# K/V projection of the prompt issued two tiles ahead of its attention, with a second buffer for the transposed input

## Chip, cores and metric

One Trainium2 chip, all 8 cores, each with its own share of the work and no communication between them. The metric is the device time in microseconds (us) of the slowest core; lower is better. The profile is of core 5, the slowest core of one profiled execution.

## What is computed

One layer of a streaming encoder over four prompt streams of 4096 frames (1024 wide) and 32 running streams of 32 new frames each. The reference, cut:

```python
xn = rms_norm(x, g_pre_mix)
x_lru, gate, c_q, c_kv, k_r = split(xn @ w_in)          # 512, 512, 256, 128, 32 columns
xc, conv_new = causal_conv(x_lru, conv0, conv_w, conv_b)
h, h_last = rglru(xc, h0, ...)                          # gated linear recurrence over time
y_lru = h * gelu(gate)
q = rms_norm(c_q, g_q) @ w_uq;  q_rope = apply_rope(q[..., 64:])
ckv_new = rms_norm(c_kv, g_kv); krope_new = apply_rope(k_r)
q_lat = q_nope @ w_uk                                   # 8 heads, latent width 128
o_lat = softmax(mask(q_lat ckv' + q_rope krope') * scale) ckv
mix = concat(y_lru, o_lat w_uv) @ w_out
x = x + rms_norm(mix, g_post_mix)
hid = relu(rms_norm(x, g_pre_mlp) @ w_up)
x = x + rms_norm(square(hid) @ w_down, g_post_mlp)
```

The mask lets a frame see all chunks of 64 frames up to its own. Besides x, the new K/V entries, the last state and the last three convolution inputs are outputs.

## The kernel before, in words

Two cores share a prompt stream. The stream has 32 blocks of 128 frames; a core owns every other one, 16 in all, and computes queries, attention and feed-forward for those. K/V and the recurrence are computed on both cores for all 32 blocks. The unit of the program is a tile p (0 to 15): blocks 2p and 2p+1, one of which is owned. Four tiles make a supertile (`stile`): four attentions, and then one feed-forward stage `ffn` (L956) over the four owned blocks. After the fourth, the sample streams follow with their own attention and feed-forward.

The parts of a tile:
- `norm_transpose` (L540), once per block: load x_in, Square, Ln, Exp and scaling on ScalarE into the single buffer xs, eight transposes on TensorE into bank 0, a copy on VectorE into half of xnT (L288).
- `kv_block` (L562), once per block: eight matmuls into bank 4, norm, rotary part on VectorE, two transposes into bank 5, two copies on ScalarE into KT and krT.
- `lru` (L596), once per tile: 32 matmuls of xnT into banks 4 and 5, the convolution on VectorE, eight gate sigmoids on ScalarE, and then for each of four column groups Exp, square, Ln, Exp, product and a scan.
- `front` (L1111), once per tile: xnT_own and hsel selected from the two blocks, the gate projection with four more sigmoids, and the queries (`owned_front_q`, L668), whose transposes go through bank 0 twice; its last instruction copies qrT out of bank 0 (L709).
- `attn` (L854): for tile p, 2p+2 key blocks times two groups of four heads. Such a unit is two score matmuls (three with a mask), an Exp on ScalarE into PT, a matmul with V and an addition to Lacc on VectorE. At the end the softmax sum: a matmul of Lacc with ones, Ln, Exp, a product.
- `mix_and_prep` (L911): output projection, norms, transposes for the feed-forward; it uses banks 4 and 5 in the background.

What sets the order: instructions aren't issued at once but recorded in lists. The background list of tile p is the mix of tile p-1, then K/V of the two blocks of tile p+1, then its `lru`, then its `front`. `safe_merge` (L1053) folds each part into the list so far, one instruction from each in turn, but an instruction of the later part waits as long as the list still holds one that reads or writes what it writes, or writes what it reads; within a part nothing is reordered. `sched_merge` (L765) then folds the background into the attention of tile p by estimated start times, in which each dependence costs HOP = 0.6 us (L763) and a matmul of 512 columns 0.43 us. Both lists keep their own order. All of it is flushed before the softmax sum of tile p, and the engines execute in order. The loads of function tables on ScalarE aren't written in the kernel; they appear where an Exp or Ln is followed by a Sigmoid or the other way round.

`phase_switch` (L370) stands ahead of and behind each feed-forward stage. It is a memset on VectorE that writes every key in the set `klog`, which R() and W() fill:

```python
def phase_switch():
    keys = list(klog["keys"])
    S.op("dve", lambda e: e.memset(stat[:, 63:64], 0.0), reads=[], writes=keys + ["PHASE"])
    klog["keys"] = set()
```

The loads of feed-forward weights (L961) name their keys without R() and W(), so they wait for the memset only if something else has put their buffer into the set. wup has two buffers of 256 columns (L266). The loads of x_in are issued one block ahead, but not into a tile whose predecessor is the last or the second last of a supertile (`last_prefetch`), because x_in lies in memory that the feed-forward stage uses.

Of the kernel before, what the change touches and what calls it, by code (L numbers as in the profile page):

```python
# [14 lines left out]
NB = 32  # L15
NOWN = 16
# [145 lines left out]
def build_nc():  # L162
# [103 lines left out]
    wup = [sb(f"wup{i}", [128, 8, 256], BF16) for i in range(NWS)]  # L266
    wdn_off = []
# [20 lines left out]
    xnT = sb("xnT", [128, 8, 256], BF16, aM)  # L288
# [251 lines left out]
    def norm_transpose(src_rows, col0, next_rows=None):  # L540
        sl = xcnt[0] % 2
        xcnt[0] += 1
        xt = x_in[sl]
        kx = ("x_in", sl)
        if not xpre[0]:
            dma(xt[:], src_rows, R(), W(kx))
        xpre[0] = False
        if next_rows is not None:
            nsl = xcnt[0] % 2
            dma(x_in[nsl][:], next_rows, R(), W(("x_in", nsl)))  # L550
            xpre[0] = True
        c = newstat(2)
        act(xs[:], xt[:], AF.Square, reads=R(kx), writes=W("xs", ("stat", c)), accum_out=stat[:, c:c + 1])
        rstd_from(c, D, c + 1)
        act(xs[:], xt[:], AF.Copy, reads=R(kx, ("stat", c + 1)), writes=W("xs"), scale=stat[:, c + 1:c + 2])
        for ch in range(8):
            tr(banks_bf[0][:, ch * 128:(ch + 1) * 128], xs[:, ch * 128:(ch + 1) * 128], ident_bf[:],
               reads=R("xs", "ident_bf"), writes=W(BK(0)))
        cp("dve", xnT[:, :, col0:col0 + 128], banks_bf[0][:, :].rearrange("p (c t) -> p c t", c=8),
           reads=R(BK(0)), writes=W("xnT"))  # L560

    def kv_block(col0, tab_idx, out_ckv_rows, out_kr_rows, Vd, KTd, krTd, kV, kKT, kkrT):  # L562
        kb1 = BK(4)
        for ch in range(8):
            mm(banks[4][:, 0:160], xnT[:, ch, col0:col0 + 128], w_in_bf[:, ch, 1280:1440], ch == 0, ch == 7,
               reads=R("xnT", "w_in_bf"), writes=W(kb1))
# [29 lines left out]
    def lru(nreal, sample):  # L596
        for ct in range(4):
            bk = 4 + ct % 2
            off = 0
            kb_ = BK(bk)  # L600
            for ch in range(8):
                mm(banks[bk][:, off:off + nreal], w_in_bf[:, ch, ct * 128:(ct + 1) * 128], xnT[:, ch, 0:nreal],
                   ch == 0, ch == 7, reads=R("xnT", "w_in_bf"), writes=W(kb_))
            if not sample:
                cp("act", xl_p[:, ct, 3:3 + nreal], banks[bk][:, off:off + nreal], reads=R(kb_), writes=W(("xl", ct)))
            else:
                for s_ in range(4):
                    cp("act", xl_s[:, ct, s_, 3:35], banks[bk][:, off + s_ * 32:off + (s_ + 1) * 32],
                       reads=R(kb_), writes=W(("xl", ct)))
# [398 lines left out]
    def sample_prep(bgm):  # L1008
        XLK_ = [("xl", ct) for ct in range(4)]
        HTK_ = [("hT", ct) for ct in range(4)]  # L1010
        dma(st_h_sb[:], st_h, R(), W("st_h"))
# [9 lines left out]
        cp("dve", xnT_own[:], xnT[:, :, 0:128], reads=R("xnT"), writes=W("xnT_own"))  # L1021
# [8 lines left out]
    def program():  # L1030
# [9 lines left out]
        kr_p_v = kr_p.rearrange("(b p) d -> b p d", p=128)  # L1040
        for stile in range(4):
# [47 lines left out]
            def phaseA_parts(p_, j_, load_x1=True, last_prefetch=True):  # L1089
                parts = []  # L1090
                if load_x1:
                    parts.append(record(lambda: dma(x1[:, j_, :], xp_own_v[p_], R(), W(("x1", j_)))))
                for rb in range(2):
                    b = 2 * p_ + rb
                    nxt = xp_all_v[b + 1] if (b + 1 < NB and (rb == 0 or last_prefetch)) else None

                    def one(b=b, rb=rb, nxt=nxt):
                        norm_transpose(xp_all_v[b], rb * 128, nxt)
                        kv_block(rb * 128, b, ckv_p_v[b], kr_p_v[b], V[:, b, :], KT[:, b * 128:(b + 1) * 128],
                                 krT[:, b * 128:(b + 1) * 128], ("V", b), ("KT", b), ("krT", b))  # L1100
                    parts.append(record(one))

                def l_():
                    lru(256, False)
                    if p_ == NOWN - 1:
                        dma(h_p, hstate[:], R([("hstate", ct) for ct in range(4)]), W())
                        dma(conv_p, xl_p[:, :, 0:3], R(XLK), W())
                parts.append(record(l_))
                return parts

            def front(p_, BS, bgm):  # L1111
                ts("dve", xnT_own[:], xnT[:, :, 0:128], sel[:, 0:1], None, ALU.mult, None, reads=R("xnT", "sel"), writes=W("xnT_own"))
                stt(xnT_own[:], xnT[:, :, 128:256], sel[:, 1:2], xnT_own[:], ALU.mult, ALU.add,
                    reads=R("xnT", "sel", "xnT_own"), writes=W("xnT_own"))
# [8 lines left out]
            for j in range(4):  # L1123
                p = stile * 4 + j
                BS = BSS[j % 2]
                if j == 0:
                    if stile == 0 or not CROSS_STILE:
                        m_ = []
                        for part in phaseA_parts(p, j) + [record(front, p, BS, False)]:
                            m_ = safe_merge(m_, part)  # L1130
# [23 lines left out]
                if j < 3 or (CROSS_STILE and stile < 3):  # L1154
                    jn = (j + 1) % 4
                    m_ = list(bg)
                    for part in (phaseA_parts(p + 1, jn, load_x1=(j < 3), last_prefetch=(j < 2))
                                 + [record(front, p + 1, BSS[jn % 2], True)]):
                        m_ = safe_merge(m_, part)
                    bg[:] = m_  # L1160
                elif SAMPLE_PREP_BG and stile == 3 and j == 3:
# [223 lines left out]
```

How the kernel before makes its waits and increments, by code:

```python
    def emit(self, eng_name, engine, esems, dsems):  # L139
        maxw = {}
        for o in self.ops[eng_name]:
            for kind, d in o.waits:
                if kind == "dma":
                    key = ("dma",) + d.dsem
                    val = d.dtarget
                    sem = dsems[d.dsem[0]][d.dsem[1]]
                else:
                    key = ("eng", d.eng)
                    val = self.cum[d.eng][d.idx]
                    sem = esems[d.eng]
                if maxw.get(key, 0) >= val:
                    continue
                maxw[key] = val
                engine.wait_ge(sem, val)
            ins = o.fn(engine)
            if o.dma:
                ins.then_inc(dsems[o.dsem[0]][o.dsem[1]], 16)
            elif o.inc:
                ins.then_inc(esems[eng_name], 1)
# [1098 lines left out]
        @block.gpsimd  # L1258
        def _(g):
            S.emit("pool", g, esems, dsems)
            for q in ("pool", "scr"):
                st = S.dma_state[q]
                for i in range(S.n_dma[q]):
                    if st["cnt"][i]:
                        g.wait_ge(dsems[q][i], 16 * st["cnt"][i])
# [1 line left out]
        @block.sync  # L1267
        def _(sp):
            S.emit("sp", sp, esems, dsems)
            st = S.dma_state["sp"]
            for i in range(S.n_dma["sp"]):
                if st["cnt"][i]:
                    sp.wait_ge(dsems["sp"][i], 16 * st["cnt"][i])
```

## Time and profile before

| what | us |
|---|---|
| median of 2 runs | 2797.23 (2796.38 to 2798.08) |
| profiled execution, slowest core | 2821.15 |
| its span, first to last instruction, core 5 | 2819.0 |
| spans of the eight cores | 2760.0 to 2819.0 |
| TensorE matmuls busy | 1867.3 (66%) |
| ScalarE busy | 1154.1 (41%) |
| VectorE busy | 1094.5 (39%) |
| GpSimd busy | 213.1 (8%) |

Busy times are summed over the whole span and say nothing of which wait ends last in a stage. Times in rows count from the start of the span. The stretches by tile: preparation to 85 us, tiles 0 to 3 up to 490, mix and feed-forward to 682; tiles 4 to 7 to 1060, mix and feed-forward to 1248; tiles 8 to 11 to 1682, then to 1866; tiles 12 to 15 to 2387, then to 2562; the sample streams to 2819. A tile's stretch begins at the softmax sum of the tile before it (tiles 0, 4, 8 and 12 have none ahead), and ends at its own.

### The profile page before, as it was taken

To read this page: it belongs to the slowest core of one execution; us is meant where nothing else is said; L and a number is where in the kernel's file an instruction comes from. 1 tells how busy PE (TensorE), PEld (TensorE's weight loads), DVE (VectorE), ACT (ScalarE), POOL (GpSimd) and SP (SyncE) were. 2 spreads that over 40 slices of the span, in tenths; PEclk is the share of its full clock that TensorE was granted. 3 is DMA by queue.
4 is the path that set the end of the run, shared out by engine and by line. 5 is a ranking of instruction groups with operands and counts; after the bars stand their busy time and mean duration, and the time that the engine had idled before them with its cause. 6 is when DMAs were issued, how large, how long until landed. Compare 5 with 4: busy or idle time off the path is not lost.

```text
span 2819.0 us, 33585 instructions; the slowest of 8 cores (2760.0 to 2819.0 us)
## 1 busy us (share of the span) xinstructions
PE 1867.3 (66%) x7830; PEld 744.1 (26%) x7830; DVE 1094.5 (39%) x2499; ACT 1154.1 (41%) x2523; POOL 213.1 (8%) x299
## 2 busy tenths in 40 slices
PE   2335554796467557866857758966859685795965
PEld 0222222232222223322222223311222222332332
DVE  2444445002555551025556650035555563004510
ACT  1344454212455552114545542037574766203520
POOL 1000000210000002100000003100000000312110
PEclk9855665776577668865667767866666585997755
DMA  7321024533000002330000003320000001346525
GB/s 168 78 56 41 18 46 85 120 117 108 18 27 3 16 18 69 114 109 18 10 18 19 2 17 90 120 83 18 10 17 2 2 10 16 90 135 90 39 71 162
DMA packets 196753, 158.65 MB, mean 56 GB/s; under 512 B 56912, under 2 KB 184400, under 8 KB 196048
## 3 DMA queue, kind: packets, MB, share of 16 engines
q1 hardware_dynamic: 159744, 131.70, 15.5%
q0 software_dynamic: 36816, 24.81, 6.5%
q8 instruction: 68, 1.11, 0.2%
q14 instruction: 125, 1.02, 0.1%
HBM read 169.63 MB, written 28.43 MB: 70 GB/s over the span
## 4 chain that ended last, share of the span: by engine, by line
PE 49%; ACT 16%; DVE 15%; issue 9%; DMA 9%; DVEq 1%; ACTq 0%; SPq 0%; POOL 0%; POOLq 0%
PE bank L401 45%; DMA wup<-wup_bf 4%; ACT L415 4%; PE bank L405 4%; DVE xc L428 2%; DMA wdn<-wdn_bf 2%; ACT t_s L415 2%; ACT PT L415 2%; DVE hT L653 1%; DVE Lacc L425 1%; ACT stat L415 1%; ACT t_i L415 1%; ACT t_r L415 1%; DVE t_s L425 1%; DMA stg_in<-w_in 1%
## 5 line engine op out<-in xcount | busy, mean ns | idle before, releaser
L425 DVE TENSOR_TENSOR Lacc<-Lacc,PT 128x512 f32<-128x512 f32 (+1 forms) x640 | 396.5, 635 | 231.4 <-ACT PT L415 196.1
L415 ACT ACTIVATE PT<-bank 128x512 bf16<-128x512 f32 (+1 forms) x676 | 370.3, 554 | 276.1 <-PE bank L401 151.9
L401 PE MATMUL bank<-qlatT,KT 128*128 128x512 bf16 (+1 forms) x672 | 304.8, 454 | 60.1 <-DVE stat L372 60.1
L401 PE MATMUL bank<-xn2T,wup 128*128 128x512 bf16 (+1 forms) x1280 | 289.9, 395 | 63.1 <-DMA wup<-wup_bf 46.2
L401 PE MATMUL bank<-PT,V 128*128 128x512 bf16 (+1 forms) x672 | 300.2, 452 | 38.1 <-ACT PT L415 37.5
L401 PE MATMUL bank<-wdn,hid 128*128 128x512 bf16 x1088 | 290.2, 432 | 30.6 <-DMA wdn<-wdn_bf 22.3
L401 PE MATMUL bank<-qrT,krT 32*128 32x512 bf16 (+1 forms) x672 | 297.1, 442 | 0.4 <-DVE qrT L434 0.4
L434 DVE COPY ff_sb<-bank 128x512 f32<-128x512 f32 x34 | 21.2, 683 | 654.6 <-ACT ff_sb L415 328.7
L401 PE MATMUL bank<-xnT_own,w_in_bf 128*128 128x128 bf16 x544 | 62.8, 309 | 215.5 <-ACT g_b L433 192.0
L415 ACT ACTIVATE rl<-bank 128x512 f32<-128x512 f32 (+1 forms) x160 | 85.3, 533 | 265.9 <-PE bank L401 249.1
L425 POOL TENSOR_TENSOR hid<-rl 128x512 bf16<-128x512 f32 (+1 forms) x160 | 145.6, 911 | 575.5 <-ACT rl L415 575.5
L401 PEld LDWEIGHTS bank<-xn2T,wup 128*128 128x128 bf16 x1280 | 130.1, 112 | 221.7 <-issue 162.5
L401 PEld LDWEIGHTS bank<-wdn,hid 128*128 128x128 bf16 x1088 | 114.8, 107 | 204.5 <-issue 176.0
L415 ACT ACT_TABLE_LOAD x123 | 157.8, 1283 | 9.1 <-DVE g_a L425 2.8
L401 PEld LDWEIGHTS bank<-qrT,krT 32*128 32x128 bf16 x672 | 62.6, 93 | 359.4 <-issue 358.4
L434 POOL COPY xl_p<-xl_p 128x3 f32<-128x3 f32 x64 | 18.0, 281 | 1688.2 <-DVE xc L428 1588.0
L415 ACT ACTIVATE ff_sb<-bank 128x512 f32<-128x512 f32 x34 | 19.8, 598 | 303.6 <-PE bank L401 303.6
L401 PE MATMUL bank<-xc_bf,Wa_bd 128*128 128x256 bf16 (+1 forms) x68 | 23.5, 345 | 151.8 <-ACT t_i L415 139.9
L401 PEld LDWEIGHTS bank<-xnT_own,w_in_bf 128*128 128x128 bf16 x544 | 55.3, 143 | 226.8 <-issue 226.7
L401 PE MATMUL bank<-xnT,w_in_bf 128*128 128x256 bf16 (+1 forms) x544 | 94.2, 342 | 31.4 <-DVE rtmp L425 25.6
L401 PEld LDWEIGHTS bank<-PT,V 128*128 128x128 bf16 x672 | 70.0, 105 | 129.3 <-issue 119.1
L428 DVE SCALAR_TENSOR_TENSOR xc<-xl_p,vecs,xc 128x256 f32<-128x256 f32 x192 | 93.0, 484 | 19.2
(171 smaller groups left out, 2199.3 us busy)
## 6 DMA issues: line engine op xcount, KB each, us to landing
wup<-wup_bf SPq DMA_DIRECT2D x80, 512.0 KB, 4.1
wdn<-wdn_bf SPq DMA_DIRECT2D x80, 512.0 KB, 3.5
x_in<-xp_all SPq DMA_DIRECT2D x32, 512.0 KB, 3.8
x<-xp_own SPq DMA_DIRECT2D x16, 512.0 KB, 4.6
wup_bf<-w_up POOLq DMA_DIRECT2D x8, 1024.0 KB, 8.7
wdn_bf<-w_down POOLq DMA_DIRECT2D x8, 1024.0 KB, 9.0
y_own<-ff_sb SPq DMA_DIRECT2D x16, 512.0 KB, 2.7
stg_in<-w_in SPq DMA_DIRECT2D x8, 720.0 KB, 6.4
```

The costliest lines, as they stand in the source:

```text
L401: return S.op("pe", lambda e: e.matmul(out_ap, lhsT, rhs, start=start, stop=stop), reads=reads, writes=writes, atom=atom, cost=max(0.06, f ...
L405: return S.op("pe", lambda e: e.transpose(out_ap, in_ap, ident_ap), reads=reads, writes=writes, cost=0.13)
L415: return S.op("act", lambda e: e.activation(out_ap, in_ap, func, **kw), reads=reads, writes=writes, cost=0.25 + fsz(out_ap) / 1400.0)
L425: return S.op(eng, lambda e: e.tensor_tensor(out_ap, in0, in1, op), reads=reads, writes=writes, cost=ecost(eng, out_ap))
L428: return S.op("dve", lambda e: e.scalar_tensor_tensor(out_ap, in0, scalar, in1, op0, op1), reads=reads, writes=writes, cost=ecost("dve", o ...
L434: return S.op(eng, lambda e: e.tensor_copy(out_ap, in_ap), reads=reads, writes=writes, cost=ecost(eng, out_ap))
L653: S.op("dve", lambda e, ct=ct: e.tensor_tensor_scan(hT[:, ct, 0:nreal], t_r[:, ct, 0:nreal], t_i[:, ct, 0:nreal], hstate[:, ct:ct + 1], AL ...
```

## The change

Two buffers hold the transposed input: xnT for even tiles and wup[0], the first up-projection weight buffer, for odd ones. `phaseA_parts` is split: `partsA(q)` is the norm and K/V of the two blocks of tile q, `partsB(q)` the load of x1, the `lru` and the `front`. A table `emitA` gives for each tile the attention with which its partsA is issued: two tiles earlier, but for tiles 5, 9 and 13 one tile earlier, so that wup[0] holds no input during a feed-forward stage. In the background of tile p now stand, in this order: the mix of tile p-1, partsA(p+1) if its turn is p, partsB(p+1), partsA(p+2) if its turn is p. The prefetch of x_in is cut where two consecutive tiles are issued in different supertiles.

```diff
@@ -264,6 +264,8 @@
     wup = [sb(f"wup{i}", [128, 8, 256], BF16) for i in range(NWS)]
+    XNB = [None, None]
+    XN = {"t": None, "k": None}
     wdn_off = []
@@ -285,7 +287,10 @@
     xs = sb("xs", [128, D], BF16, aM)
-    xnT = sb("xnT", [128, 8, 256], BF16, aM)
+    xnT_a = sb("xnT", [128, 8, 256], BF16, aM)
+    XNB[0] = (xnT_a, "xnT")
+    XNB[1] = (wup[0], ("wup", 0))
+    XN["t"], XN["k"] = XNB[0]
     xnT_own = sb("xnT_own", [128, 8, 128], BF16, aM)
@@ -556,14 +561,14 @@
                reads=R("xs", "ident_bf"), writes=W(BK(0)))
-        cp("dve", xnT[:, :, col0:col0 + 128], banks_bf[0][:, :].rearrange("p (c t) -> p c t", c=8),
-           reads=R(BK(0)), writes=W("xnT"))
+        cp("dve", XN["t"][:, :, col0:col0 + 128], banks_bf[0][:, :].rearrange("p (c t) -> p c t", c=8),
+           reads=R(BK(0)), writes=W(XN["k"]))
 
...
         for ch in range(8):
-            mm(banks[4][:, 0:160], xnT[:, ch, col0:col0 + 128], w_in_bf[:, ch, 1280:1440], ch == 0, ch == 7,
-               reads=R("xnT", "w_in_bf"), writes=W(kb1))
+            mm(banks[4][:, 0:160], XN["t"][:, ch, col0:col0 + 128], w_in_bf[:, ch, 1280:1440], ch == 0, ch == 7,
+               reads=R(XN["k"], "w_in_bf"), writes=W(kb1))
         sl = tcnt[0] % 2
@@ -599,8 +604,8 @@
             for ch in range(8):
-                mm(banks[bk][:, off:off + nreal], w_in_bf[:, ch, ct * 128:(ct + 1) * 128], xnT[:, ch, 0:nreal],
-                   ch == 0, ch == 7, reads=R("xnT", "w_in_bf"), writes=W(kb_))
+                mm(banks[bk][:, off:off + nreal], w_in_bf[:, ch, ct * 128:(ct + 1) * 128], XN["t"][:, ch, 0:nreal],
+                   ch == 0, ch == 7, reads=R(XN["k"], "w_in_bf"), writes=W(kb_))
             if not sample:
@@ -1008,6 +1013,7 @@
         HTK_ = [("hT", ct) for ct in range(4)]
+        XN["t"], XN["k"] = XNB[0]
         dma(st_h_sb[:], st_h, R(), W("st_h"))
@@ -1018,7 +1024,7 @@
         dma(conv_s, xl_s[:, :, :, 32:35], R(XLK_), W())
-        cp("dve", xnT_own[:], xnT[:, :, 0:128], reads=R("xnT"), writes=W("xnT_own"))
+        cp("dve", xnT_own[:], XN["t"][:, :, 0:128], reads=R(XN["k"]), writes=W("xnT_own"))
         for ct in range(4):
@@ -1038,6 +1044,16 @@
         kr_p_v = kr_p.rearrange("(b p) d -> b p d", p=128)
+        emitA = [-1, -1] + [0] * (NOWN - 2)
+        for q_ in range(2, NOWN):
+            e_ = q_ - 2
+            if e_ % 4 == 3:
+                e_ = q_ - 1
+            emitA[q_] = e_
+
+        def epoch(e_):
+            return 0 if e_ < 0 else e_ // 4
+
         for stile in range(4):
@@ -1086,32 +1102,43 @@
 
-            def phaseA_parts(p_, j_, load_x1=True, last_prefetch=True):
+            def setxn(p_):
+                XN["t"], XN["k"] = XNB[p_ % 2]
+
+            def partsA(q_):
+                setxn(q_)
                 parts = []
-                if load_x1:
-                    parts.append(record(lambda: dma(x1[:, j_, :], xp_own_v[p_], R(), W(("x1", j_)))))
+                lp = (q_ + 1 < NOWN) and (epoch(emitA[q_ + 1]) == epoch(emitA[q_]))
                 for rb in range(2):
-                    b = 2 * p_ + rb
-                    nxt = xp_all_v[b + 1] if (b + 1 < NB and (rb == 0 or last_prefetch)) else None
+                    b = 2 * q_ + rb
+                    nxt = xp_all_v[b + 1] if (b + 1 < NB and (rb == 0 or lp)) else None
 
...
                     parts.append(record(one))
+                return parts
+
+            def partsB(q_, jn, BSn, bgm, load_x1):
+                setxn(q_)
+                parts = []
+                if load_x1:
+                    parts.append(record(lambda: dma(x1[:, jn, :], xp_own_v[q_], R(), W(("x1", jn)))))
 
...
                     lru(256, False)
-                    if p_ == NOWN - 1:
+                    if q_ == NOWN - 1:
                         dma(h_p, hstate[:], R([("hstate", ct) for ct in range(4)]), W())
...
                 parts.append(record(l_))
+                parts.append(record(front, q_, BSn, bgm))
                 return parts
...
             def front(p_, BS, bgm):
-                ts("dve", xnT_own[:], xnT[:, :, 0:128], sel[:, 0:1], None, ALU.mult, None, reads=R("xnT", "sel"), writes=W("xnT_own"))
-                stt(xnT_own[:], xnT[:, :, 128:256], sel[:, 1:2], xnT_own[:], ALU.mult, ALU.add,
-                    reads=R("xnT", "sel", "xnT_own"), writes=W("xnT_own"))
+                ts("dve", xnT_own[:], XN["t"][:, :, 0:128], sel[:, 0:1], None, ALU.mult, None, reads=R(XN["k"], "sel"), writes=W("xnT_own"))
+                stt(xnT_own[:], XN["t"][:, :, 128:256], sel[:, 1:2], xnT_own[:], ALU.mult, ALU.add,
+                    reads=R(XN["k"], "sel", "xnT_own"), writes=W("xnT_own"))
                 for ct in range(4):
@@ -1124,9 +1151,9 @@
                 if j == 0:
-                    if stile == 0 or not CROSS_STILE:
+                    if stile == 0:
                         m_ = []
-                        for part in phaseA_parts(p, j) + [record(front, p, BS, False)]:
+                        for part in partsA(0) + partsB(0, 0, BS, False, True) + partsA(1):
                             m_ = safe_merge(m_, part)
@@ -1151,14 +1178,19 @@
                         O=banks[2 + hh][:, :], L=banks[4 + hh][:, :], kO=BK(2 + hh), kL=BK(4 + hh), fin=fin_p, li=hh))
-                if j < 3 or (CROSS_STILE and stile < 3):
+                if p + 1 < NOWN:
                     jn = (j + 1) % 4
                     m_ = list(bg)
-                    for part in (phaseA_parts(p + 1, jn, load_x1=(j < 3), last_prefetch=(j < 2))
-                                 + [record(front, p + 1, BSS[jn % 2], True)]):
+                    plist = []
+                    if emitA[p + 1] == p:
+                        plist += partsA(p + 1)
+                    plist += partsB(p + 1, jn, BSS[jn % 2], True, load_x1=(j < 3))
+                    if p + 2 < NOWN and emitA[p + 2] == p:
+                        plist += partsA(p + 2)
+                    for part in plist:
                         m_ = safe_merge(m_, part)
                     bg[:] = m_
-                elif SAMPLE_PREP_BG and stile == 3 and j == 3:
+                if SAMPLE_PREP_BG and stile == 3 and j == 3:
                     bg[:] = safe_merge(list(bg), record(sample_prep, True))
```

## Rows read from the trace of the kernel before

**Rows 1.** Chain that ended last, shares of the span by engine (the page)

```profile
PE 49%; ACT 16%; DVE 15%; issue 9%; DMA 9%; DVEq 1%; ACTq 0%; SPq 0%; POOL 0%; POOLq 0%
```

**Rows 2.** Stretches, core 5: us, PE, PEld, DVE, ACT, POOL busy, clock, DMA share

```profile
226.00:312.00 86.00, 43.21 (x211) 22.08 (x209) 40.93 (x106) 39.28 (x95) 1.83 (x6) 0.58 0.21 46
...
1356.00:1463.00 107.00, 72.37 (x309) 27.17 (x307) 60.42 (x138) 56.76 (x127) 0.90 (x4) 0.69 0.06 18
...
1573.00:1682.00 109.00, 78.13 (x335) 28.60 (x333) 65.20 (x146) 60.92 (x135) 0.90 (x4) 0.70 0.05 12
...
1991.00:2119.00 128.00, 89.76 (x353) 31.03 (x351) 70.31 (x154) 81.73 (x155) 2.12 (x4) 0.70 0.05 15
```

**Rows 3.** Timeline of tile 1, TensorE, and the VectorE copy of qrT

```profile
252.95 1.22 PE L401 MATMUL bank<-w_in_bf,xnT 128*128 128x160 bf16 x8 [1.14 <-ACT xn2T L433]
...
262.77 1.87 PE L401 MATMUL bank<-xnT,w_in_bf 128*128 128x256 bf16 x8 [2.94 <-DVE rtmp L425]
...
311.89 3.78 PE L401 MATMUL bank<-Lacc,ones_f 128*128 128x512 f32 x4
...
312.07 0.68 DVE L434 COPY qrT<-bank 32x1024 bf16<-32x1024 bf16 x1 [1.26 <-PE bank L405]
```

**Rows 4.** Timeline of TensorE, start of the prompt and tile 0

```profile
93.80 1.01 PE L405 MATMUL bank<-ident_bf,xs 128*128 128x128 bf16 x8 [11.20 <-ACT xs L415]
...
108.78 0.29 PE L405 MATMUL bank<-ident_bf,kv_bf 128*32 128x128 bf16 x1
...
155.28 0.61 PE L401 MATMUL bank<-qlatT,KT 128*128 128x512 bf16 x1
...
177.19 1.86 PE L401 MATMUL bank<-xnT,w_in_bf 128*128 128x256 bf16 x8 [2.94 <-DVE rtmp L425]
```

**Rows 5.** Timeline of ScalarE in tile 1, statistics of mix and block

```profile
246.66 0.28 ACT L415 ACTIVATE stat<-stat,epscol 128x1 f32<-128x1 f32 x1
...
246.85 1.04 ACT L415 ACTIVATE xs<-x_in 128x1024 bf16<-128x1024 f32 x1
...
247.88 0.19 ACT L415 ACTIVATE stat<-stat 128x1 f32<-128x1 f32 x1
```

**Rows 6.** Stretches of tile 13 (five) and 9, only PT: PE, PEld, DVE, ACT

```profile
1991.00:2030.00 39.00, 9.71 (x19) 2.25 (x19) 12.81 (x20) 12.35 (x21) 0.72 0.06 15
2030.00:2049.00 19.00, 7.44 (x18) 1.79 (x18) 12.26 (x19) 10.73 (x18) 0.91 0.04 9
2049.00:2064.00 15.00, 4.20 (x11) 1.06 (x11) 5.85 (x10) 5.55 (x10) 1.00 0.25 77
2064.00:2090.00 26.00, 4.76 (x8) 0.97 (x8) 6.03 (x10) 4.48 (x8) 0.57 0.00 0
2090.00:2119.00 29.00, 0.00 (x0) 0.00 (x0) 0.00 (x0) 0.00 (x0) 0.50 0.00 0
...
1416.00:1427.00 11.00, 0.38 (x1) 0.10 (x1) 0.69 (x1) 0.04 (x1) 0.79 0.24 88
```

**Rows 7.** Timeline of ScalarE: first gate of tile 13, last of tile 9

```profile
1431.80 0.47 ACT L415 ACTIVATE t_i<-bank,vecs 128x256 f32<-128x256 f32 x1
...
2064.42 1.28 ACT L415 ACT_TABLE_LOAD   x1
2065.72 0.47 ACT L415 ACTIVATE t_r<-bank,vecs 128x256 f32<-128x256 f32 x1
```

**Rows 8.** Groups of ScalarE, table loads: tile 11, then tile 13

```profile
L415 ACT ACT_TABLE_LOAD x4 | 5.1, 1283 | 0.5 <-DVE g_a L425 0.4
...
L415 ACT ACT_TABLE_LOAD x16 | 20.5, 1283 | 0.4
```

**Rows 9.** Timeline at the feed-forward stage after tile 7

```profile
1081.98 0.06 DVE L372 MEMSET stat<- 128x1 f32 x1 [2.81 <-ACT xn2T L433]
...
1082.29 9.84 PE L401 MATMUL bank<-xn2T,wup 128*128 128x512 bf16 x32 [1.96 <-DVE stat L372]
```

**Rows 10.** DMA issues: tile, engine, count, KB each, median us to landing

```profile
wup<-wup_bf SPq DMA_DIRECT2D x80, 512.0 KB, 4.1
```

## Prediction

> **What bounds the kernel now.** I read the chain of waits first, then the stretches tile by tile, then the order of instructions inside single tiles. The chain is half TensorE, with ScalarE, VectorE and bare issue behind it and DMA at 9% [rows 1]: no engine is full, the kernel is a row of dependent steps. The stretches say where. Tile 1 (8 units of attention; a unit is one key block for four heads) takes 86 us, tile 9 (40 units) 107 us, tile 11 (48 units) 109 us [rows 2]. From tile 1 to tile 9, 32 more units cost 21 us, though a unit needs over 1 us of TensorE (in dense attention 18 units pass in 19 us [rows 6]). So up to about tile 11 a tile lasts as long as its background chain, and attention lies in the gaps of it. Tile 13 (56 units) jumps to 128 us, with ScalarE busy for 81.7 us instead of 60.9.
>
> In tile 1 the chain reads: softmax sum of tile 0 (6 us), mix and its norm, during which both input norms of the next tile run hidden, to the first K/V matmul at 252.95; K/V projections to the first recurrence matmul at 262.77; recurrence and front to the sum of this tile at 311.89 [rows 3]. That is 27 + 9.8 + 49.1 us. In the last 59 us nothing of attention is left, and each step waits for the one before.
>
> **What the change does to that order.** Nothing is computed less: 32 K/V blocks, 16 recurrences and 16 fronts remain. Only the order changes, and the planner that orders the background never lets a later part pass an earlier one on a shared buffer. Now: mix, K/V of the next tile, recurrence, front. After: mix, recurrence, front, K/V of the tile after next. I counted where each K/V pair lands from the table of emission times: two pairs before the attention of tile 0, then one at the end of the background of tiles 0, 1, 2, 4, 5, 6, 8, 9, 10, 12, 13; tiles 3, 7, 11, 14 get none, and tiles 4, 8, 12 also keep one in its old place.
>
> *The new tail.* The new pair's transposes write bank 0, which the front uses until its last copy, so they can't start before the front is over; its second norm needs the buffer xs that the first pair's transposes read, so it isn't hidden in the mix any more either. What then follows is what the trace shows once, at the very start: from the first transpose (93.80) to the last one of the second block (108.78 plus 0.29) 15.3 us [rows 4]. The first transpose waits for the copy of qrT (over at 312.75), where the sum of the tile now starts at 311.89 [rows 3]: 0.9 us. TensorE executes in order, so the tile's sum and the next tile's attention stand behind this tail: 16.2 us each time, though no one needs its data yet. Twelve such tails (one before tile 0, eleven in tiles): +194 us. Bounds: 0, if it ran beside something, and 16.2; I take the upper, because the row it comes from is the same sequence with nothing beside it, which is how a tile ends.
>
> *The link removed.* K/V no longer stand between mix and recurrence. In tiles 1, 2, 3, 5, 6, 7 that is 9.8 us each [rows 3] (few or no units fall into it): -59 us. In tile 0 the recurrence starts 21.9 us after the attention (155.28 to 177.19) [rows 4]; it could start at once, beside the four units: I take 18 of the 21.9, -18 us. In tiles 4, 8, 12 nothing is removed.
>
> *The second norm leaves the mix.* Its Square (1.04 us and its read) stands ahead of the mix's own Exp, at 246.85 between 246.66 and 247.88 [rows 5], and its eight transposes alternate with the mix's: some 1.2 + 1.0 us in 11 tiles: -24 us.
>
> *The late tiles (9, 10, 11, 13, 14).* Here attention fills the K/V link: in tile 13 the mix ends at 39 us with 21 units done, the link takes 19 us and 18 units, the convolution up to the sigmoids 15 us and 10 units, and the eight gate sigmoids 26 us with 8 units among them, and for the last 29 us attention is over [rows 6]. The last is a trap: Exp and Sigmoid need different function tables, and where the planner puts a unit's Exp between two sigmoids each change costs a load of 1.28 us [rows 7]. Tile 13 has 16 loads, tile 11 only 4 [rows 8], because in tiles up to 11 the attention is used up first (in tile 9 one Exp is left when the link ends, and the sigmoids start at 71 us [rows 6]). Without the link the sigmoids come 15 units earlier (18 less the 3 in which the first recurrence matmuls run): at unit 34, over at unit 42. So tile 9 (40 units) is caught by six units, tiles 10 and 11 by eight, and tiles 13 and 14 stay caught. Time of the last sigmoid, from the tile's start (1356 for tile 9): now 76 us in tile 9, 71 and 5 [rows 6, 7], likewise 80 in tile 10 and 78 in tile 11, and 98 in tile 13. After: 38 + 3 + 17 + 20 to 23 = 78 to 81 us (34 + 3 + 17 + 23 = 77 in tile 11). Tiles 9, 10, 11: +2, +1, -1. In tiles 11, 13, 14 there are 6, 14 and 18 units left, which now fall into the rest of the recurrence; that stretch has room on TensorE, so I charge about half of the 1.2 us that a unit takes with the background beside it (19 units in 22 us in tile 9): +3, +9, +14 with some loads more. Sum: +2 +1 +2 -8 (-17 + 9) and -3 for tile 14, in which I add 3 for loads at the front's sigmoids: -3 us in all. What is won by the early start is eaten by the loads, and the tails, counted above, remain.
>
> The Trainium skill bears on the size of this. ScalarE: Activation LUTs, What ACT_TABLE_LOAD costs, gives a change of set 1283 ns for the load and about 1380 ns more for a drain, 2.66 us. The row agrees on the load and shows no drain: it ends at 2065.70 and the sigmoid starts at 2065.72. By the page the some 40 new loads would cost 55 us more than I charge; the row decides.
>
> *The up-projection's first weights.* The second buffer is wup[0]. Its key now stands in the set that the phase switch writes, so the load of the first weight group waits for the memset. Now it has been in place for long: the memset is at 1081.98 and the first matmul at 1082.29 [rows 9]. After, a DMA of 4.1 us lies between [rows 10], and the second group queues behind it on SP. Four prompt feed-forward stages: 4 x 4.3 = +17 us. Bounds 0 and 8 (both loads in a row); 4.3 is what the first one alone takes. The sample stage doesn't use the buffer. The stages are then bound by these same loads, so nothing catches up.
>
> The x_in loads only shift: with the new emission times the load is late at tiles 4, 8, 12 only, as it is now, and the one at the end of tile 3, 7, 11 was hidden. Its transfer share is 5 to 21% [rows 2]. Zero; at worst 4 us in three tiles.
>
> **Sum.** 194 - 59 - 18 - 24 - 3 + 17 = +107 us. The profiled execution took 2821.15 us (span 2819.0) and would take 2928; it lies 24 us over the median of the runs, 2797.23, and its chain is the same. Applied to the median: 2904 us, 3.8% slower. A measurement of this kernel tells about 2% from no change, so the line is at 2853.
>
> **Rivals.**
> (A) *The K/V tail is free, the change does what it is named for.* If the tail ran beside the sum (6 us) and the start of the next tile, each tail would cost little. For it: nobody waits for its data, and engines are mostly idle there. Against it: the tail's last transposes stand in TensorE's queue ahead of the sum, and [rows 4] show what they wait for. It decides at a price per tail of (194 - 107)/12 = 7.3 us: below that the kernel isn't slower than before; at 0 it takes 2904 - 194 = 2710 us. With the tail no dearer than the link, 9.8 us, it is 2904 - 77 = 2827.
> (B) *The sigmoids stay clear of attention in tiles 9 to 11.* Then the sigmoid stage lasts 5 us instead of 20 to 23, about 50 us less in three tiles, but the 20 units in it need their 1.2 us of TensorE, so some 30 us less: 2874 us. For it: the planner's costs, not the chip's times, set the place. Against it: the same planner put them at unit 49 in tile 13, and the order ahead of them is fixed.
> (C) *More tables.* With the norm gone from the mix the sigmoids may come at unit 31, so that tile 7 (32 units) is touched, and in tiles 13 and 14 the front's four sigmoids as well: six to ten more pairs of 2.6 us, +25: 2929 us.
>
> **How the numbers follow.** Forecast 0.50; A 0.05; B 0.15; C 0.15; a mixture that I don't see, such as the granted clock (0.50 at the bare end of tile 13's chain, which is 1.2 GHz, 0.91 where attention is dense [rows 6]), or a bank conflict I have missed, 0.15. Range 2840 to 2955: below, B with tails of about 13 us; above, C with 8 us per feed-forward stage. Above 2853 lie the forecast, C, most of B and two thirds of the unseen: slower 0.87. Under it A, split between faster and same, and the rest: same 0.10, faster 0.03.
>
> **What would show it.** Tile 3 and tile 7 get shorter by about 12 us, tiles 4, 8 and 12 longer by 16; in tile 1 the first recurrence matmul follows the mix at once and 15 us of K/V work stand between the copy of qrT and the sum. Table loads: 4 in tiles 1 to 8, 14 or more in tiles 10 and 11. The memset ahead of each prompt feed-forward stage is followed by some 4 us without a matmul. I am wrong if tiles with both parts are no longer than now, or if tiles 10 and 11 keep 4 loads.

## Result, and the profile after

The changed kernel takes 2931.5 us against 2802.9 us before (medians of 11 and 10 runs): 1.048 times the time before, 95% interval 1.044 to 1.052. Forecast were 2904 us and a ratio of 1.038; the direction and the range hold, and the change in time is 129 us where 107 were forecast, 22 us short. The profile before is of an execution in which cores 4 to 7 were granted a lower clock than cores 0 to 3 (medians 0.705 and 0.736) and took some 30 us longer, core 5 longest, so that below cores 0 to 3 of both executions stand beside the slowest ones.

The page of the kernel after, whose slowest core is core 3: the span, the busy times, the chain, and the group of table loads (busy us, mean ns, idle before). The last line is that group on the page of the kernel before.

```profile
span 2930.1 us, 33547 instructions; the slowest of 8 cores (2883.1 to 2930.1 us)
...
PE 1871.3 (64%) x7830; PEld 736.4 (25%) x7830; DVE 1095.8 (37%) x2499; ACT 1236.6 (42%) x2577; POOL 219.3 (7%) x299
...
PE 43%; ACT 19%; DVE 16%; DMA 11%; issue 10%; DVEq 1%; SPq 0%; ACTq 0%; POOLq 0%
...
L420 ACT ACT_TABLE_LOAD x177 | 227.1, 1283 | 9.7 <-DMA vecs<-vec 2.8
...
L415 ACT ACT_TABLE_LOAD x123 | 157.8, 1283 | 9.1 <-DVE g_a L425 2.8
```

TensorE does the same 7830 matmuls, and on these two cores in the same time (1871.3 us for 1867.3); on cores 0 to 3 of both executions it takes 61 us longer for them, which the section on the terms takes up. ScalarE is busy for 1236.6 us instead of 1154.1, and 69 of the 82 us are table loads: 177 for 123, each of 1283 ns as in [rows 8]. In the chain TensorE has 43% instead of 49%, ScalarE 19 for 16, DMA 11 for 9 [rows 1].

The stretches of tiles 1, 3, 5, 7, 9, 11 and 13 after (columns as in [rows 2]):

```profile
237.10:323.70 86.60, 41.01 (x210) 21.80 (x209) 40.57 (x106) 39.90 (x95) 1.88 (x6) 0.64 0.20 46
414.70:493.70 79.00, 42.87 (x198) 18.67 (x197) 40.84 (x93) 37.16 (x83) 2.87 (x8) 0.67 0.30 55
788.70:893.40 104.70, 59.78 (x258) 25.07 (x257) 51.17 (x122) 49.03 (x111) 1.18 (x4) 0.63 0.06 18
1001.10:1103.40 102.30, 64.53 (x245) 23.40 (x244) 51.01 (x109) 59.57 (x109) 2.12 (x4) 0.65 0.01 1
1401.00:1528.10 127.10, 81.67 (x305) 29.27 (x304) 60.60 (x138) 76.02 (x141) 2.12 (x4) 0.61 0.05 15
1656.50:1773.70 117.20, 89.01 (x294) 27.25 (x293) 60.53 (x125) 73.15 (x129) 2.12 (x4) 0.62 0.01 1
2093.90:2234.40 140.50, 104.06 (x353) 31.28 (x352) 70.82 (x154) 84.91 (x157) 2.12 (x4) 0.62 0.03 9
```

Tile 1 takes 86.6 us for 86, tile 9 127.1 for 107, tile 11 117.2 for 109, tile 13 140.5 for 128 [rows 2]. Tile 3, which has no K/V pair any more, went from 90 to 79. One core's tile is a rough measure: before, tile 9 takes 100 to 119 us and tile 13 121 to 141 us by the core, after 127 and 139 to 141 us on all eight. The end of tile 1 on TensorE answers to [rows 3]:

```profile
307.95 1.01 PE L410 MATMUL bank<-ident_bf,qr_bf 128*32 128x128 bf16 x8 [2.39 <-DVE qr_bf L430]
309.90 1.01 PE L410 MATMUL bank<-ident_bf,xs 128*128 128x128 bf16 x8 [0.93 <-DVE qrT L439]
311.85 1.23 PE L406 MATMUL bank<-w_in_bf,wup 128*128 128x160 bf16 x8 [0.94 <-DVE wup L439]
314.22 1.01 PE L410 MATMUL bank<-ident_bf,xs 128*128 128x128 bf16 x8 [1.15 <-ACT xs L420]
317.68 1.22 PE L406 MATMUL bank<-w_in_bf,wup 128*128 128x160 bf16 x8 [2.44 <-DVE kv_f L430]
...
323.27 0.27 PE L410 MATMUL bank<-ident_bf,V 128*128 128x128 bf16 x1 [4.04 <-DVE kv_bf L439]
...
323.68 3.42 PE L406 MATMUL bank<-Lacc,ones_f 128*128 128x512 f32 x4
```

The front's last transposes (308 in this list) end at 308.96. Before, the softmax sum started right behind them, at 311.89, ahead of the copy of qrT [rows 3]. Now it starts 14.7 us after their end: transposes of the first block, its projection out of wup, transposes of the second, its projection (waiting for VectorE), the last transposes. That is the tail, step for step as it was taken from the start of the prompt; it was put at 16.2 us. All eleven tiles that have a K/V pair at the end show it, with 14.7 to 15.4 us; in tiles 3, 7, 11, 14 and 15, and in all sixteen before, the sum starts without it.

Tile 9 on PT alone answers to [rows 6], which shows the tile's last unit in its last stretch:

```profile
1401.00:1435.00 34.00, 8.34 (x17) 1.76 (x17) 11.33 (x18) 10.79 (x19) 0.75 0.15 50
1435.00:1453.00 18.00, 4.93 (x12) 1.14 (x11) 6.24 (x10) 5.69 (x10) 0.78 0.00 0
1453.00:1482.00 29.00, 6.61 (x11) 1.09 (x10) 5.87 (x9) 5.65 (x10) 0.50 0.00 0
1482.00:1528.00 46.00, 1.17 (x2) 0.21 (x2) 2.57 (x4) 1.16 (x2) 0.50 0.01 3
```

By the time that the mix is over (34 us) 19 units are through, the convolution takes 18 us and 10 units, and the sigmoids fall among the next ten units, with 18 loads in the tile:

```profile
L420 ACT ACT_TABLE_LOAD x18 | 23.1, 1283 | 0.4
```

The feed-forward stages begin like this, in the first stage (memset, the loads of wup as one group, first matmul) and in the second (the first two loads, first matmul); the row of before is in [rows 9]:

```profile
515.97 0.06 DVE L377 MEMSET stat<- 128x1 f32 x1 [3.49 <-issue]
516.12 27.53 SPq L387 DMA_DIRECT2D wup<-wup_bf  x5
...
527.52 8.97 PE L406 MATMUL bank<-xn2T,wup 128*128 128x512 bf16 x32 [13.89 <-DMA wup<-wup_bf]
...
1126.16 1.00 SPq L387 DMA_DIRECT2D wup<-wup_bf  x2
...
1131.46 1.86 PE L406 MATMUL bank<-xn2T,wup 128*128 128x512 bf16 x4 [7.77 <-DMA wup<-wup_bf]
```

The first matmul comes 11.5, 5.4, 5.4 and 4.5 us after the memset in the four prompt stages, 26.8 us in all, instead of 0.3 each: 25.6 us more. Over the eight cores it is 8.4 to 14.6 us in the first stage and 4.3 to 5.4 us in the others.

### The profile page after: what moved, and what is told of

It is laid out like the page before. It is cut to its first block, busy times and chain, and to the rows that moved or that the text cites. A ratio compares the mean times of both kernels' runs of the same rounds, so it can differ in the third digit from the quotient of the medians.

```text
span 2930.1 us, 33547 instructions; the slowest of 8 cores (2883.1 to 2930.1 us)
## 1 busy us (share of the span) xinstructions
PE 1871.3 (64%) x7830; PEld 736.4 (25%) x7830; DVE 1095.8 (37%) x2499; ACT 1236.6 (42%) x2577; POOL 219.3 (7%) x299
## 4 chain that ended last, share of the span: by engine, by line
PE 43%; ACT 19%; DVE 16%; DMA 11%; issue 10%; DVEq 1%; SPq 0%; ACTq 0%; POOLq 0%
PE bank L406 39%; ACT L420 6%; DMA wup<-wup_bf 4%; PE bank L410 4%; DMA wdn<-wdn_bf 4%; ACT PT L420 2%; DVE xc L433 2%; DVE Lacc L430 2%; ACT t_s L420 2%; ACT xs L420 1%; ACT stat L420 1%; DVE mix_sb L433 1%; DVE hT L658 1%; ACT t_i L420 1%; ACT t_r L420 1%
## 5 line engine op out<-in xcount | busy, mean ns | idle before, releaser
L406 PE MATMUL bank<-qlatT,KT 128*128 128x512 bf16 (+1 forms) x672 | 327.8, 488 | 60.0 <-DVE stat L377 60.0
L406 PE MATMUL bank<-PT,V 128*128 128x512 bf16 (+1 forms) x672 | 321.5, 484 | 60.1 <-ACT PT L420 58.6
L406 PE MATMUL bank<-xn2T,wup 128*128 128x512 bf16 (+1 forms) x1280 | 265.1, 370 | 97.6 <-DMA wup<-wup_bf 81.9
L406 PE MATMUL bank<-qrT,krT 32*128 32x512 bf16 (+1 forms) x672 | 316.4, 471 | 0.0
L406 PE MATMUL bank<-wdn,hid 128*128 128x512 bf16 x1088 | 258.7, 392 | 42.4 <-DMA wdn<-wdn_bf 32.9
L420 ACT ACT_TABLE_LOAD x177 | 227.1, 1283 | 9.7 <-DMA vecs<-vec 2.8
L406 PEld LDWEIGHTS bank<-xn2T,wup 128*128 128x128 bf16 x1280 | 123.0, 107 | 238.8 <-issue 135.4
L406 PEld LDWEIGHTS bank<-wdn,hid 128*128 128x128 bf16 x1088 | 105.0, 99 | 194.8 <-issue 85.8
L439 POOL COPY xl_p<-xl_p 128x3 f32<-128x3 f32 x64 | 24.0, 375 | 1714.0 <-DVE xc L433 1714.0
L406 PEld LDWEIGHTS bank<-qlatT,KT 128*128 128x128 bf16 x672 | 77.5, 115 | 81.8 <-issue 74.5
```

Of the source, the lines that this page charges most:

```text
L406: return S.op("pe", lambda e: e.matmul(out_ap, lhsT, rhs, start=start, stop=stop), reads=reads, writes=writes, atom=atom, cost=max(0.06, f ...
L420: return S.op("act", lambda e: e.activation(out_ap, in_ap, func, **kw), reads=reads, writes=writes, cost=0.25 + fsz(out_ap) / 1400.0)
L439: return S.op(eng, lambda e: e.tensor_copy(out_ap, in_ap), reads=reads, writes=writes, cost=ecost(eng, out_ap))
```

## Experiments

All ratios are to the kernel before, run on the same chip beside them.

**1. The key of wup[0] kept out of the phase switch.**

```diff
-    def phase_switch():
-        keys = list(klog["keys"])
+    def phase_switch(skip=()):
+        keys = [k for k in klog["keys"] if k not in skip]
...
-            phase_switch()
+            phase_switch(skip=(("wup", 0),))
```

> The changed kernel, but the phase switch ahead of a prompt feed-forward stage leaves the key of wup[0] out, so the first weight group can be loaded early again. Theory (the memset gates that load): the gap from the memset to the first up-projection matmul, 11.6 us in the first stage and about 5 us in the other three, closes to 0.3 us in all four; the kernel gets 25 to 28 us faster than the changed one, ratio to before about 1.038. Rival (the stage is bound by its later weight loads, so an early first group is given back in it): the gap closes but the stage ends no earlier, ratio stays at 1.048.

Measured 2919.4 us, ratio 1.040 (1.036 to 1.045), 12 us less than the changed kernel by the medians and 0.8% by the ratios (22 us); the two intervals just touch. VectorE's memset and TensorE's first matmul of the first stage:

```profile
518.62 0.06 DVE L377 MEMSET stat<- 128x1 f32 x1 [3.22 <-ACT xn2T L438]
```

```profile
518.93 9.56 PE L406 MATMUL bank<-xn2T,wup 128*128 128x512 bf16 x32 [2.38 <-DVE stat L377]
```

The gap is back at 0.3 us, in all four stages. The wait is real, and the rival was right in part: over the eight cores of each profile gaps and feed-forward stages together take 632 us in the changed kernel and 617 us here, so some 15 us are won, and in the first stage the matmuls themselves take 161 us instead of 155, which gives back half of its gap.

**2. K/V of tile p+2 ahead of recurrence and front of tile p+1.**

```diff
-                    plist += partsB(p + 1, jn, BSS[jn % 2], True, load_x1=(j < 3))
                     if p + 2 < NOWN and emitA[p + 2] == p:
                         plist += partsA(p + 2)
+                    plist += partsB(p + 1, jn, BSS[jn % 2], True, load_x1=(j < 3))
```

> The changed kernel with one swap: in each background list the K/V pair of tile p+2 stands ahead of recurrence and front of tile p+1, instead of behind. The emission table, both buffers and the wup key stay. Theory (the order costs, not the distance): the tail behind the front is gone and the link of about 10 us between mix and recurrence is back, tables return to 4 loads in tiles 6, 9 and 10 (7 and 11 have no pair and keep theirs). Against before: +27 for the first weights, +15 for the second pair before tile 0, +29 for a second pair in tiles 4, 8, 12, -14 for tiles 3, 7, 11, 14 without one: +57 us, ratio about 1.020. Rival (looking two tiles ahead costs in itself, by the shared buffers or the extra pairs): within 20 us of the changed kernel, ratio 1.04 or more.

Measured 2818.7 us, ratio 1.004 (1.000 to 1.007). Tiles 5 and 9:

```profile
776.30:867.00 90.70, 51.58 (x255) 23.66 (x257) 51.22 (x122) 47.29 (x111) 0.86 (x4) 0.73 0.07 21
1366.50:1469.60 103.10, 67.29 (x301) 26.61 (x304) 60.59 (x138) 56.68 (x127) 0.91 (x4) 0.73 0.06 18
```

90.7 us for 104.7, and 103.1 for 127.1. This is the decisive run: the same work, the same buffers, the same emission table as the changed kernel, one swap, and nearly all of the loss is gone; none of the sixteen tiles has a tail. The swap moves the sigmoids too (133 table loads for 177), so that this run alone doesn't separate tail and tables. It is better than expected (1.020), and the tables aren't the reason: tile 12 has only 4 loads where it had 18 before, but on cores 0 to 3 takes 135 us on average, for 126 before. Shorter than before are tiles 5, 6, 9, 10 and 13, by 39 us together, and the granted clock is higher in them (0.71 to 0.79 for 0.65 to 0.72). Why it is higher is not shown.

**3. Sigmoids indivisible.** The loop over the four column groups with its eight matmuls and eight sigmoids becomes a function `gates`, the front's four sigmoids `gsig`:

```diff
+    def atomic(fn_):
+        if S.defer is None:
+            return fn_()
+        k0 = len(S.defer)
+        fn_()
+        flat = []
+        for it in S.defer[k0:]:
+            flat.extend(it if isinstance(it, list) else [it])
+        S.defer[k0:] = [flat]
...
+        atomic(gates)
...
+        atomic(gsig)
```

> The changed kernel with the eight gate sigmoids of a tile and their matmuls recorded as one indivisible item, and the front's four sigmoids as another, so that the planner can put no attention Exp between them. Theory (table loads are on the path): loads fall from 177 to about 70, the sigmoid stage of tiles 6, 7, 9 to 15 lasts about 7 us instead of 10 to 28, the units that ran in it come later at 1.2 us each, so 10 to 14 us less in each of eight tiles: 80 to 110 us faster than the changed kernel, ratio about 1.015. Rival (the loads lie beside TensorE's work, which paces these stretches): under 20 us faster.

Measured 2832.8 us, ratio 1.009 (1.006 to 1.013): 99 us less than the changed kernel. Loads fell to 69. Tiles 9, 15 and 7, and the group of loads:

```profile
1394.90:1506.90 112.00, 80.85 (x305) 28.13 (x304) 60.55 (x138) 57.68 (x127) 1.18 (x4) 0.64 0.06 16
2291.70:2401.60 109.90, 90.04 (x360) 28.73 (x359) 66.43 (x156) 64.97 (x152) 0.00 (x0) 0.76 0.02 2
1000.20:1090.10 89.90, 64.15 (x246) 23.04 (x245) 50.64 (x109) 46.12 (x99) 1.18 (x4) 0.69 0.01 1
```

```profile
L420 ACT ACT_TABLE_LOAD x69 | 88.5, 1283 | 9.5 <-DVE g_a L430 4.4 <-DMA vecs<-vec 2.8
```

112.0 us for 127.1, 109.9 for 121.2, 89.9 for 102.3. In tile 9 the sigmoid stage lasts 5 us instead of 28. The sigmoids with attention between them are on the path, as the theory had it, and the rival (under 20 us) fell.

**4. The front's transposes in bank 4.**

```diff
-        owned_front_q(tab_ap, BS, cqb, cql, qlb)
+        owned_front_q(tab_ap, BS, cqb, cql, qlb, tb=4)
```

(in `owned_front_q` bank 0 becomes bank tb throughout)

> The changed kernel with the front's transposes (cqn and qr) going through bank 4 in the background instead of bank 0, so that the norms and transposes of the next K/V pair may run beside recurrence and front; the projections themselves still share banks 4 and 5 with the front and stay behind it. Theory (the tail is serial because of shared banks): the stretch from the last front transpose to the softmax sum shrinks from about 16 to 10 or 11 us in eleven tiles, 50 to 60 us faster than the changed kernel, ratio about 1.028. Rival (the tail is bound by its own chain of K/V steps, whose norms were nearly hidden): under 15 us faster.

Measured 2931.1 us, ratio 1.044 (1.037 to 1.052): no gain that can be told from none, where 50 to 60 us were expected; the rival (under 15 us) held. The end of tile 1 and, on PT alone, the start of tile 9:

```profile
312.42 1.01 PE L410 MATMUL bank<-ident_bf,qr_bf 128*32 128x128 bf16 x8 [2.40 <-DVE qr_bf L430]
314.36 1.22 PE L406 MATMUL bank<-w_in_bf,wup 128*128 128x160 bf16 x8 [0.93 <-DVE qrT L439]
318.38 1.22 PE L406 MATMUL bank<-w_in_bf,wup 128*128 128x160 bf16 x8 [2.80 <-DVE rtmp L430]
...
324.56 3.78 PE L406 MATMUL bank<-Lacc,ones_f 128*128 128x512 f32 x4
```

```profile
1387.10:1427.10 40.00, 10.59 (x22) 2.51 (x22) 14.79 (x23) 13.81 (x24) 0.76 0.13 42
1427.10:1445.10 18.00, 4.62 (x12) 1.09 (x11) 6.07 (x9) 5.62 (x10) 0.78 0.00 0
```

The norms did leave the tail, which is now 11.1 us (313.43 to 324.56) instead of 14.7, and 11.0 to 12.5 us in all eleven tiles. But they are back in the mix, which in tiles 9, 10 and 13 ends at 39 or 40 us with 23 or 24 units through instead of at 33 or 34 with 18 or 19. The theory of the shared bank was right about the place and wrong about the price: what it takes off the end it puts on at the front.

**5 to 7. The repairs together.** Run 5 is the kernel before with experiment 3's edit alone. Run 6 is the changed kernel with the edits of 1, 2 and 3. Run 7 is it with the edits of 1 and 3.

> The kernel before, with the gate sigmoids of a tile as one indivisible item and the front's four as another, and nothing else. Theory (each pair of loads between two units is on the path, here too): loads fall from 123 to about 69, tiles 12 to 15 get 6 to 11 us shorter each and the others stay, 30 to 45 us less, ratio about 0.987. Rival (the block holds up attention as much as the loads did): ratio 0.996 or more.

Measured 2716.6 us, ratio 0.970 (0.964 to 0.976), with 69 loads: better than both kernels, and some 90 us less where 30 to 45 were expected. Tiles 12 to 15, where all 54 loads went, have 64 of the 72 us by which cores 0 to 3 are shorter.

> The changed kernel with K/V ahead of the recurrence (as in e2_kvfirst), the key of wup[0] left out of the phase switch (as in e1_nolog) and indivisible sigmoids (as in e3_atom). Theory (three separate costs that add): from the 1.0035 of e2_kvfirst, -0.008 for the first weights and -0.017 for about 64 fewer loads in tiles 7, 11, 13, 14, 15: ratio about 0.978. Against e5_before_atom this is what two tiles of distance are worth by themselves: about 0.01 better by the theory; rival: distance is worth nothing, ratio equal to that of e5_before_atom or above.

Measured 2737.3 us, ratio 0.972 (0.966 to 0.979). Against run 5 the rival holds: looking two tiles ahead gains nothing that these runs can tell, where 0.01 was expected.

> The changed kernel in its own order, with both repairs that don't touch the order: indivisible sigmoids and the key left out. Theory: 1.0094 - 0.008 = 1.001. What stands between this and e6_kvfirst_all (about 0.023, some 65 us) is the order alone, the tail behind the front against the link ahead of the recurrence: about 14 us in each of tiles 5, 6, 9, 10, 13, less in 1 and 2. Rival (the order costs only through the tables): within 0.005 of e6_kvfirst_all.

Measured 2818.2 us, ratio 1.006 (1.002 to 1.009). Tiles 5, 9 and 13, first of run 7, then of run 6:

```profile
785.90:891.30 105.40, 59.67 (x257) 25.12 (x256) 51.17 (x122) 48.97 (x111) 1.18 (x4) 0.63 0.06 18
1385.50:1497.70 112.20, 80.87 (x306) 28.12 (x305) 60.66 (x138) 57.65 (x127) 1.19 (x4) 0.64 0.06 17
2012.40:2143.80 131.40, 102.60 (x353) 31.75 (x352) 70.50 (x154) 66.76 (x143) 1.18 (x4) 0.63 0.03 10
```

```profile
782.60:873.60 91.00, 51.36 (x258) 23.21 (x257) 51.22 (x122) 47.38 (x111) 0.85 (x4) 0.74 0.07 21
1341.20:1438.90 97.70, 62.73 (x306) 25.41 (x305) 60.47 (x138) 56.55 (x127) 0.90 (x4) 0.80 0.06 19
1948.50:2059.00 110.50, 86.85 (x354) 30.53 (x353) 69.91 (x154) 65.53 (x143) 1.18 (x4) 0.75 0.03 7
```

The order alone costs 14.4, 14.5 and 20.9 us in these tiles, and 81 us in the medians (some 65 expected), with 69 loads in both. It isn't the tables only. But not all of it need be the tail: in the rows of run 7 TensorE is busy 8, 18 and 16 us longer for the same matmuls, at a granted clock of 0.63 or 0.64 for 0.74 to 0.80.

## Why the prediction was right, and where its terms were off

The reading held: tiles are background chains, and the change moves K/V to a place behind the front where nothing runs beside it; in the late tiles it leaves a place where attention filled its waits. The terms of the sum against the profiles, in us (a prediction per tile is the sum of its tail, link and norm terms). The first measured column is core 3 after less core 5 before, the second the mean of cores 0 to 3 after less that of cores 0 to 3 before:

| where | predicted | slowest cores | cores 0 to 3 |
|---|---|---|---|
| before tile 0, and tile 0 | +14 | +11.0 | +12.3 |
| tiles 1, 2 | +4 each | +0.8, +3.0 | +1.8, +3.4 |
| tile 3 | -12 | -11.0 | -8.3 |
| tiles 4, 8, 12 | +16 each | +16.7, +8.7, +12.1 | +18.6, +5.0, +9.8 |
| tiles 5, 6 | +4 each | +11.4, +12.4 | +11.1, +7.1 |
| tile 7 | -12 | +4.7 | +3.1 |
| tiles 9, 10, 11 | +16, +15, 0 | +20.5, +17.8, +8.8 | +20.8, +18.2, +13.1 |
| tiles 13, 14 | +6, -5 | +12.4, -16.5 | +4.3, -12.5 |
| first weights, four stages | +17 | +26 | +23 |
| sum of the rows | +104 | +138 | +131 |

The sum in the prediction is 107 and not 104, because it takes -3 for the late tiles, whose terms as they stand there add up to -6. (The rows are rounded.) The misses have both signs and partly cancel: the eleven tails were put 15 us too high together and tile 14 came out 8 to 12 us lower than forecast, while tiles 5, 6, 7 and 11 and the first weights were put too low. That the total came so near is in part luck.

*The tail.* Right in its mechanism, 14.7 to 15.4 us instead of 16.2. Runs 6 and 7 show that the order, tail against link, is worth some 80 us without any table effect, the clock that comes with it included. Rival A, a free tail, fell: TensorE's queue does hold the softmax sum behind it.

*The link removed, tiles 5 and 6.* Here the step failed that said that few or no units fall into the link. Before, three units in tile 5 and seven in tile 6 came after the mix and ran in its waits; after, two to four more than these are still left when the mix ends, in tiles 5 to 7. They now stand beside the convolution: in tile 5 the sigmoids start 21 us after the mix instead of 26, so only about 5 us of the 9.8 are won.

*The sigmoids' place.* Forecast at unit 34, they come at unit 27 or 28 in every tile from 7 to 14 that has a mix. Two things were mis-sized: the mix, rid of the second norm, ends at unit 18 or 19 and not at 21, and the time from there to the sigmoids holds 9 units, not 13. So tile 6 is caught too (8 loads) and tile 7 wholly (14 loads), which turned its -12 into +4.7. This is rival C's mechanism, further on than rival C put it. It brought 54 more loads, where some 40 were counted. Tiles 9 and 10 then came out 3 to 5 us above the forecast. Tile 11 is 9 to 13 us above it: the last sigmoid comes at 80 us (78 before, 77 forecast), but 11 units instead of 6 are left then, and the rest of the tile takes 37 us instead of 31.

*The second norm.* Put at 2.2 us per tile, and not shown as a saving of time: from core 5 before to core 3 after the mix ends between 5.3 us earlier (tile 10) and 1.5 us later (tile 5). Run 4, with the norms and transposes of both blocks in the mix, ends it 6 us later in tiles 9, 10 and 13.

*Tile 14.* Its -16.5 is no gain of the change alone: before, the same tile ran for 40 us at the 1.2 GHz level while TensorE was busy throughout.

```profile
2150.00:2190.00 40.00, 40.00 (x109) 10.01 (x109) 20.31 (x45) 16.36 (x35) 0.00 (x0) 0.50 0.02 5
```

It took 145 us there on five of the eight cores and 129 to 133 us on three, and after 128 to 130 us on all.

*First weights.* The wait was found before the result; its size was 26 us for 17. In the last three stages it is 4.3 to 5.4 us by the core, about as forecast; the miss is the first stage, 11.5 us on core 3. Conversions of feed-forward weights are still being issued there (at 513.55 and 525.20, by GpSimd), and the loads share the DMA engines with them; that this is the reason was not tested.

*What lies outside the rows.* On the slowest cores the spans differ by 111 us and not by 138. The feed-forward stages, from their first matmul to the memset behind them, take 646 us on core 5 before and 607 us on core 3 after. That isn't the change's doing: on core 5 the granted clock was 0.77 to 0.83 in the first three of them, on cores 0 to 3 it was 0.89 to 0.94 and the stages took 611 us, for 609 us on the same cores after. On cores 0 to 3 the spans differ by 136 us, near the 131 of the rows and the 129 of the medians.

*The clock, which no term holds.* On cores 0 to 3 TensorE is busy for 1770 to 1814 us before and for 1837 to 1871 us after, 61 us more on average for the same matmuls. Core 0 before, its whole span and its tile 11; core 3 after, its whole span:

```profile
0.00:2775.40 2775.40, 1794.64 (x7830) 726.19 (x7830) 1094.74 (x2499) 1153.38 (x2523) 213.06 (x299) 0.73 0.23 57
1558.80:1662.90 104.10, 69.19 (x330) 27.23 (x329) 64.99 (x146) 60.76 (x135) 0.90 (x4) 0.81 0.05 13
...
0.00:2930.10 2930.10, 1871.34 (x7830) 736.40 (x7830) 1095.79 (x2499) 1236.63 (x2577) 219.29 (x299) 0.71 0.21 54
```

Tile 11 has fewer matmuls after, without its K/V pair, and TensorE is busy 89 us in it at 0.62 for 69 at 0.81. Runs 6 and 7 differ alike: 1785 and 1850 us on average over their eight cores. So a lower clock comes with the order and the sigmoids, and part of what they cost may lie in it. How much of the 129 us that is, no run separates, since none changes the clock and leaves the order.

*Rivals B and C.* B (sigmoids clear of attention in tiles 9 to 11) is refuted by the 18 loads in each. C was right that tile 7 is caught, and its 2929 us is the nearest to what was measured, but by luck: no attention Exp falls between the front's four sigmoids in any tile, in 13 and 14 neither (18 loads are 16 at the gates and 2 at the front). That the load costs 1.28 us without a drain is what both traces show: behind each of the 123 and 177 loads the next instruction starts 11 or 12 ns later.

## What to carry to other kernels

When work is moved earlier "off the critical path", look up what stands in the new place: behind a serial step, on in-order queues with shared banks, it is pure added length (15 us a tile here), while its old place may have had something running beside it. Where a planner interleaves two streams by estimated costs, count what it puts between two instructions of the same function table: keeping twelve sigmoids in two blocks took 3% off the kernel before, and the prefetch added nothing to that (run 6). And a buffer that gets a second use also gets into every list that is made of keys: here a barrier began to gate a weight load that had been free. Last, before terms are read from two profiles, compare the granted clock of the two cores: here core 5's lower clock before hid that TensorE needs 61 us longer after.

## What the runs showed of the hardware that was not expected

The same work takes very different times by the granted clock. Run 5, tiles 13 and 14:

```profile
1935.80:2062.80 127.00, 101.53 (x347) 32.26 (x352) 70.97 (x154) 65.65 (x143) 1.18 (x4) 0.63 0.05 15
2062.80:2173.10 110.30, 85.06 (x359) 29.26 (x364) 71.81 (x158) 67.32 (x147) 1.18 (x4) 0.82 0.04 8
```

Tile 14 has four units more and takes 17 us less: its mean clock is 0.82, that of tile 13 is 0.63. In tile 9 of the changed kernel the sigmoid stage with its loads ran at 0.50, 1.2 GHz, for 29 us with TensorE waiting in between, where the denser stretch ahead of it had 0.78. The low level doesn't need an idle TensorE, though: in tile 9 of the kernel before, core 0 stayed at it for 48 us in which TensorE was busy throughout, as in tile 14 above.

```profile
1350.70:1398.50 47.80, 47.80 (x128) 11.77 (x127) 26.42 (x53) 21.43 (x47) 0.00 (x0) 0.50 0.05 16
```

With fewer loads and the same order the mean clock is slightly higher: 0.751 over the cores of run 5 for 0.735 over cores 0 to 3 before, 0.721 over those of run 3 for 0.711 after. Part of the 92 us that run 5 gained may lie there, but no run separates it from the loads themselves.
